# Side-by-side weight halves: 512-column matmuls in the token-major panels of a hybrid encoder layer

### Which function is being tuned?

```python
def _layer(x, past, params):
    ...
    xn = _rmsnorm(x, norm1_w)
    proj = xn @ w_in
    q, k, v, f_raw, z, xbc, dt_raw, g_att, g_ssm = _split_proj(proj)
    q = _rmsnorm(q.reshape(b, T, N_HEADS_ATT, HEAD_DIM), q_norm_w)
    k = _rmsnorm(k.reshape(b, T, N_HEADS_ATT, HEAD_DIM), k_norm_w)
    ...
    y = y.reshape(b, T, D_INNER) * jax.nn.silu(z.astype(f32))
    ...
    merged = (jax.nn.sigmoid(g_att) * (att.reshape(b, T, ATT_WIDTH) @ w_pa)
              + jax.nn.sigmoid(g_ssm) * (y_ssm @ w_pb))
    x = x + merged @ w_out
    h = _rmsnorm(x, norm2_w)
    x = x + jnp.square(jax.nn.relu(h @ w_up)) @ w_down
    new_state = (k, v, logf.astype(x.dtype), conv_new, h_new.astype(x.dtype))
    return x, new_state
```

### What was edited?

The high and low weights of a panel become the two halves of one tile. In token-major panels one matmul of 512 columns moves both halves against the high operand, into a whole bank (high by high in the first 256 columns, high by low in the second); the low operand's pass stays at 256 columns, into the first half, and the two kinds alternate. The two halves are added when the tile is emptied: ScalarE copies the first half, VectorE adds the second to it and only then frees the bank (for the output, VectorE adds both to the residual). The square of HeadNormTm and the tanh of SiluTm, which read the bank before, now read the sum in SBUF, one tile later; SiluTm has three stage buffers instead of two and one tanh buffer instead of two, and stores a tile one step later.

```diff
-        self.whi = [ctx.enter_context(nc.sbuf_tensor(f"w_hi{b}", [P, KB * PW], F32R)) for b in range(2)]
-        self.wlo = [ctx.enter_context(nc.sbuf_tensor(f"w_lo{b}", [P, KB * PW], F32R)) for b in range(2)]
+        self.pairs = [ctx.enter_context(nc.sbuf_tensor(f"w_pair{b}", [P, 2, KB * PW], F32R)) for b in range(2)]
+        self.whi, self.wlo = ([pair[:, h, :] for pair in self.pairs] for h in range(2))
...
+        self.both = [x[:].rearrange("p h (k m) -> p h k m", k=KB) for x in core.pairs]
...
+    def low_half(self, n, rows):
+
+        return self.bank(n, rows, 2 * PW)[:, PW:2 * PW]
...
+        if self.panels[j][0] and self.panels[j][2].DUAL:
+            tokens, bank, both = slice(t * P, (t + 1) * P), self.bank(n, P, 2 * PW), self.both[j % 2]
+            passes = [(x, k) for k in range(KB) for x in ((self.hi,) if n in self.running else (self.hi, self.lo) if k < KB - 1 else (self.lo, self.hi))]
+            for c in range(part * len(passes) // parts, (part + 1) * len(passes) // parts):
+                x, k = passes[c]
+                first, end = c == 0, c == len(passes) - 1
+                if x is self.hi:
+                    ins = self.nc.tensor.matmul(bank.rearrange("p (h m) -> p h m", h=2), x[:, k, tokens], both[:, :, k, :], start=first, stop=end)
+                else:
+                    ins = self.nc.tensor.matmul(bank[:, 0:PW], x[:, k, tokens], wh[:, k, :], start=first, stop=end)
+            if part == parts - 1:
+                ins.then_inc(self.full, 1)
+            return
         factors = ((self.hi, wh), (self.hi, wl)) if n in self.running else ((self.hi, wh), (self.hi, wl), (self.lo, wh))
         passes = [(x, w, k) for k in range(KB) for x, w in factors]
...
@@ class CopyTm
-            s.nc.scalar.activation(self.stage[0:rows_of(t), t, :], s.bank(n, rows_of(t), PW), ACT.Copy).then_inc(s.free, 1)
+            s.nc.scalar.activation(self.stage[0:rows_of(t), t, :], s.bank(n, rows_of(t), PW), ACT.Copy).then_inc(self.copied, 1)
 
     def dve(self, dve, i, n):
-        pass
+        s = self.stream
+        for k, t in s.mine(self, n):
+            x = self.stage[0:rows_of(t), t, :]
+            dve.wait_ge(self.copied, (i * self.per + k) * (NT + 1) + t + 1)
+            s.nc.vector.tensor_tensor(x, s.low_half(n, rows_of(t)), x, ALU.add).then_inc(s.free, 1)
...
@@ class HeadNormTm
+    def previous(self, i, n):
+
+        return self.tiles(i, n - 1) if n else []
+
+    def last_place(self, i, k):
+
+        s = self.stream
+        return max(s.position(i, tile) for n in range(s.slots) for tile, kk, t in self.tiles(i, n) if kk == k)
...
+        for tile, k, t in self.previous(i, n):
+            m, u = rows_of(t), self.before(i, k, t)
+            s.wait_free(act, i, tile)
+            if u:
+                act.wait_ge(self.summed, u)
+            s.nc.scalar.activation(self.sq[0:m, :], self.stage[k % 2][0:m, t, :], ACT.Square).then_inc(self.squared, 1)
         for n, k, t in self.tiles(i, n):
             q, m, x = i * self.per + k, rows_of(t), k % 2
-            u = self.before(i, k, t)
             if t == 0 and q > 1:
                 act.wait_ge(self.turned, self.CACHED + (q - 1) * self.GROUPS)
                 if x and q > 1:
                     act.wait_ge(self.stored, 32 * (q // 2))
             s.wait_full(act, i, n)
             s.nc.scalar.activation(self.stage[x][0:m, t, :], s.bank_of(i, n, m, PW), ACT.Copy).then_inc(self.copied, 1)
-            if u:
-                act.wait_ge(self.summed, u)
-            s.nc.scalar.activation(self.sq[0:m, :], s.bank_of(i, n, m, PW), ACT.Square).then_inc(s.free, 1)
...
+        for tile, k, t in self.previous(i, n):
+            q, m = i * self.per + k, rows_of(t)
+            if t == 0 and q >= 2:
+                dve.wait_ge(self.scaled, q - 1)
+            dve.wait_ge(self.squared, self.before(i, k, t) + 1)
+            v.tensor_reduce(self.ss[k % 2][0:m, t * self.HEADS:(t + 1) * self.HEADS], self.sq[0:m, :].rearrange("p (h d) -> p h d", d=HD),
+                            AX.X, ALU.add).then_inc(self.summed, 1)
+        for tile, k, t in self.tiles(i, n):
+            m, x = rows_of(t), self.stage[k % 2][0:rows_of(t), t, :]
+            dve.wait_ge(self.copied, self.before(i, k, t) + 1)
+            if s.made_early(i, tile):
+                dve.sem_inc(s.free, 1)
+            else:
+                v.tensor_tensor(x, s.low_half(tile, m), x, ALU.add).then_inc(s.free, 1)
         for k in self.complete(i, n - 1):
             q, ss = i * self.per + k, self.ss[k % 2][:]
             dve.wait_ge(self.summed, self.whole(i, k))
             v.tensor_scalar(ss, ss, 1.0 / HD, EPS, ALU.mult, ALU.add).then_inc(self.meaned, 1)
-        for tile, k, t in self.tiles(i, n):
-            q, m = i * self.per + k, rows_of(t)
-            if t == 0 and q >= 2:
-                dve.wait_ge(self.scaled, q - 1)
-            s.wait_free(dve, i, tile)
-            v.tensor_reduce(self.ss[k % 2][0:m, t * self.HEADS:(t + 1) * self.HEADS], self.sq[0:m, :].rearrange("p (h d) -> p h d", d=HD),
-                            AX.X, ALU.add).then_inc(self.summed, 1)
         for k in self.complete(i, n - 2):
             q, x = i * self.per + k, k % 2
             stage = self.stage[x][:].rearrange("p t (h d) -> p (t h) d", d=HD)
             dve.wait_ge(self.rooted, q + 1)
-            dve.wait_ge(self.copied, self.whole(i, k))
+            dve.wait_ge(s.free, len(s.banks) + i * s.slots + self.last_place(i, k) + 1)
...
@@ class SiluTm
-    RING = 2
+    RING = 3
...
+    def number(self, i, k, t):
+        return (i * self.per + k) * (NT + 1) + t
+
+    def previous(self, i, n):
+
+        s = self.stream
+        i, n = (i, n - 1) if n else (i - 1, s.slots - 1)
+        return [(i, n, self.number(i, k, t)) for k, t in s.mine(self, n)] if i >= 0 else []
+
+    def finish_act(self, act, i, n, u):
+        s = self.stream
+        m = rows_of(u % (NT + 1))
+        s.wait_free(act, i, n)
+        if u:
+            act.wait_ge(self.made, u)
+        s.nc.scalar.activation(self.tanh[0:m, :], self.stage[u % self.RING][0:m, :], ACT.Tanh, scale=0.5).then_inc(self.tanhed, 1)
+
     def act(self, act, i, n):
         s = self.stream
+        for ii, nn, u in self.previous(i, n):
+            self.finish_act(act, ii, nn, u)
         for k, t in s.mine(self, n):
-            u, m = (i * self.per + k) * (NT + 1) + t, rows_of(t)
+            u, m = self.number(i, k, t), rows_of(t)
             if u >= self.RING:
                 act.wait_ge(self.stored[u % self.RING], 16 * (u // self.RING))
             s.wait_full(act, i, n)
-            if u >= 2:
-                act.wait_ge(self.made, u - 1)
-            s.nc.scalar.activation(self.tanh[u % 2][0:m, :], s.bank(n, m, PW), ACT.Tanh, scale=0.5).then_inc(self.tanhed, 1)
-            s.nc.scalar.activation(self.stage[u % self.RING][0:m, :], s.bank(n, m, PW), ACT.Copy).then_inc(s.free, 1)
+            s.nc.scalar.activation(self.stage[u % self.RING][0:m, :], s.bank(n, m, PW), ACT.Copy).then_inc(self.copied, 1)
+
+    def finish_dve(self, dve, u):
+        m = rows_of(u % (NT + 1))
+        x = self.stage[u % self.RING][0:m, :]
+        dve.wait_ge(self.tanhed, u + 1)
+        self.stream.nc.vector.scalar_tensor_tensor(out=x, in0=self.tanh[0:m, :], scalar=1.0, in1=x, op0=ALU.add, op1=ALU.mult).then_inc(self.made, 1)
 
     def dve(self, dve, i, n):
         s = self.stream
         for k, t in s.mine(self, n):
-            u, m = (i * self.per + k) * (NT + 1) + t, rows_of(t)
+            u, m = self.number(i, k, t), rows_of(t)
             x = self.stage[u % self.RING][0:m, :]
-            dve.wait_ge(self.tanhed, u + 1)
-            s.wait_free(dve, i, n)
-            s.nc.vector.scalar_tensor_tensor(out=x, in0=self.tanh[u % 2][0:m, :], scalar=1.0, in1=x,
-                                             op0=ALU.add, op1=ALU.mult).then_inc(self.made, 1)
+            dve.wait_ge(self.copied, u + 1)
+            s.nc.vector.tensor_tensor(x, s.low_half(n, m), x, ALU.add).then_inc(s.free, 1)
+        for _, _, u in self.previous(i, n):
+            self.finish_dve(dve, u)
...
-        for k, t in self.stream.mine(self, n):
-            self.store(sp, (i * self.per + k) * (NT + 1) + t)
+        for _, _, u in self.previous(i, n):
+            self.store(sp, u)
...
@@ class ResidualTm
-            s.nc.vector.scalar_tensor_tensor(out=x, in0=s.bank(n, rows_of(t), PW), scalar=0.5, in1=x, op0=ALU.mult, op1=ALU.add).then_inc(s.free, 1)
+            s.nc.vector.scalar_tensor_tensor(out=x, in0=s.bank(n, rows_of(t), PW), scalar=0.5, in1=x, op0=ALU.mult, op1=ALU.add).then_inc(self.added, 1)
+            dve.wait_ge(self.added, k * (NT + 1) + t + 1)
+            s.nc.vector.scalar_tensor_tensor(out=x, in0=s.low_half(n, rows_of(t)), scalar=0.5, in1=x, op0=ALU.mult, op1=ALU.add).then_inc(s.free, 1)
...
```

More of the change, by code:

```diff
@@ L518 @@
 class CopyTm:
+    DUAL = True
     def __init__(self, sem, name, per, to_prompt, to_running, stage, norm):
```

(17 more changed lines are left out.)

### Where does the old version spend its time?

One profiled execution on the slowest core, in us unless ns is written; L12 is line 12 of the kernel. 1 busy time (PEld: TensorE's weight loads), 2 busy tenths in 40 slices (PEclk: granted clock), 3 DMA queues, 4 the chain that ended last, 5 costly groups with the idle time before them and its releaser, 6 DMA issues. The chain is left out here.

```text
span 2789.2 us, 47734 instructions
## 1 busy us (share of the span) xinstructions
PE 2712.2 (97%) x18742; PEld 2639.8 (95%) x18742; DVE 1573.4 (56%) x2970; ACT 1005.6 (36%) x2305; POOL 208.4 (7%) x307
## 2 busy tenths in 40 slices
PE   8999989999999999989999999999999999999999
PEld 8999989999998999978999889999999999999999
DVE  6345536656656567548998746454463344434434
ACT  5334336566566566543343332112231111111110
POOL 0000000000000000005555510000000000000000
PEclk9999999999999999999999999999999999999999
DMA  5342353343333244228888854433121111111112
GB/s 175 129 139 78 112 152 114 97 117 112 100 103 118 81 121 128 80 87 192 210 199 212 210 157 132 138 107 134 62 96 49 53 49 46 46 46 46 46 57 98
DMA packets 326655, 308.73 MB, mean 111 GB/s; under 512 B 66528, under 2 KB 283104, under 8 KB 326304
## 3 DMA queue, kind: packets, MB, share of 16 engines
q1 hardware_dynamic: 326432, 305.69, 37.6%
HBM read 218.32 MB, written 87.28 MB: 110 GB/s over the span
## 5 line engine op out<-in xcount | busy, mean ns | idle before, releaser
L512 PE MATMUL banks<-xn_hi,w_hi 128*128 128x352 f32 x1152 | 380.0, 330 | 11.9 <-ACTq L447 7.3
L509 PE MATMUL banks<-w_hi,xn_hi 128*128 128x256 f32 x1376 | 388.8, 287 | 1.0 <-PEq L106 1.0
L509 PE MATMUL banks<-w_lo,xn_hi 128*128 128x256 f32 x1376 | 383.6, 283 | 0.0
L512 PE MATMUL banks<-xn_hi,w_lo 128*128 128x352 f32 x1152 | 379.4, 329 | 0.0
L512 PE MATMUL banks<-xn_lo,w_hi 128*128 128x352 f32 x1152 | 379.3, 329 | 0.0
L509 PE MATMUL banks<-w_hi,xn_lo 128*128 128x256 f32 x1216 | 344.7, 283 | 0.0
L509 PEld LDWEIGHTS banks<-w_hi,xn_hi 128*128 128x128 f32 x1376 | 260.9, 190 | 2.6 <-issue 1.6
L509 PEld LDWEIGHTS banks<-w_lo,xn_hi 128*128 128x128 f32 x1376 | 261.2, 190 | 0.1
L2025 PE MATMUL banks<-mlp_uhi,w_hi 128*128 128x352 f32 x768 | 248.6, 324 | 0.0
L2025 PE MATMUL banks<-mlp_uhi,w_lo 128*128 128x352 f32 x768 | 247.7, 323 | 0.0
L2025 PE MATMUL banks<-mlp_ulo,w_hi 128*128 128x352 f32 x768 | 247.7, 322 | 0.0
(11 more groups left out here) (299 smaller groups left out, 6029.1 us busy)
## 6 DMA issues: line engine op xcount, KB each, us to landing
w_raw<-in_w_in SPq DMA_DIRECT2D x43, 1024.0 KB, 5.6
scratch_xbc<-att_co SPq DMA_DIRECT2D x32, 512.0 KB, 2.8
ssd_ab<-scratch_acum SPq DMA_DIRECT2D x64, 256.0 KB, 6.2
br_g<-scratch_gates SPq DMA_DIRECT2D x72, 176.0 KB, 4.3
w_raw<-in_w_up SPq DMA_DIRECT2D x9, 1024.0 KB, 5.7
scratch_gates<-hand_tanh SPq DMA_DIRECT2D x48, 176.0 KB, 5.7
att_k<-scratch_k_hi SPq DMA_DIRECT2D x64, 128.0 KB
scratch_z<-att_z_stage SPq DMA_DIRECT2D x64, 128.0 KB, 2.0
```

The lines of the kernel that those rows point to most:

```text
L509: ins = self.nc.tensor.matmul(self.bank(n, P, PW), x[:, k, t * P:(t + 1) * P], w[:, k, :], start=first, stop=end)
L512: ins = self.nc.tensor.matmul(self.bank(n, P, TT), w[:, k, m * P:(m + 1) * P], x[:, k, r * TT:(r + 1) * TT], start=first, stop=end)
```

### How long did it take before?

| what | value |
|---|---|
| median of 3 runs | 2787.2 us |
| the profiled execution | 2791.14 us |
| its span | 2789.2 us |
| TensorE matmul busy | 2712.2 us (97%), 18742 matmuls |
| VectorE busy | 1573.4 us (56%) |
| ScalarE busy | 1005.6 us (36%) |
| granted TensorE clock, mean | 0.991 |

### Faster or slower?

Change in run time: +0.4%.

The change makes the kernel slower: 2797.9 us median (2796.7 to 2798.5, 5 runs) against 2785.8 us (2784.3 to 2788.4, 5 runs), a ratio of 1.004 with a 95% interval of 1.003 to 1.0051, or 12 us. The profiled executions lie closer together (spans of 2789.2 and 2795.2 us), because the one of before was itself 5 us above its median.

The account below looks back on a forecast made before the run. TensorE was taken to bound the kernel where the change acts. 2787 us less 23 for joined pairs, plus 5 (2 for VectorE passes and ends of stages, 3 for attention waits), gave 2769 us, range 2759 to 2784.

Parts of the forecast that it names:

- TensorE bounds the kernel: Where the change acts: TensorE busy almost without a gap in q/k/v and output projections, z panels filling its time between softmax steps.
- the 287 ns of a row are a latency, not a price: Matmuls of 256 columns: the profile's mean is 287 ns, but successive starts in q/k/v are 0.120 us apart.
- Saving per pair: Token-major projections and z: a 512-column pass takes 0.225 us against 0.240 a pair; 14 ns times 1664 pairs, 23 us.
- the added VectorE passes mostly hide, at a price of 2 us: Emptying of every tile: adds of 0.4 us mostly hide behind 2.7 us of TensorE time; 2 us including ends of stages.
- The 3 us that were set aside for a shorter filling between softmax steps: Attention: z tiles hold some 8 of the 23 us; shorter filling lengthens some waits for scaled probabilities, taking off 3 us.
- a way to a loss: Attention's z tiles: longer way delays exponentials and scalings, 29 us of new waits outweigh 23, giving 2793 us; slower given 0.11.

### Why was the prediction wrong?

The forecast was 2769 us, 18 under the 2787 from which it started; the kernel came out 12 us slower. The main cause: each tile's second half needs a pass of 0.42 us on VectorE (0.34 us from start to start), and these passes lengthen the queue that TensorE waits for. With all of them left out the kernel took 2777.2 us, with them 2797.9: they cost 20 us. What the wide matmuls save, with the new order of the emptying, is 9 us, as measured with the adds left out. 9 saved and 20 paid are the 12 us lost, within the intervals.

- That TensorE bounds the kernel and that the 287 ns of a row are a latency, not a price: right. The starts lay 120 ns apart before, and 351.9 ns for a wide and a narrow pass after.
- Saving per pair, forecast as 14 ns from the difference between passes of 256 and 352 columns: a step that was mis-sized. Measured are 359.3 - 351.9 = 7.4 ns, or 1664 x 7.4 ns = 12 us for the kernel instead of 23. A narrow pass costs 359.3 / 3 = 119.8 ns, so a wide one costs 351.9 - 119.8 = 232.1. From 352 columns (159.5 ns) to 512 it is (232.1 - 159.5) / 160 = 0.454 ns a column, more than the 0.41 between 256 and 352 from which the forecast had drawn its line. Nearly all of a pass is its width: 159.5 / 352 and 232.1 / 512 are both 0.453 ns a column, and 119.8 / 256 is 0.468.
- The Trainium skill, page TensorE: Matmul & The Clock Gate, section "Wait — 56ns, not 53.3ns?", gives back-to-back matmuls at the 2.4 GHz clock a fixed cost of about 2.5 ns each, beside their columns. By that figure I estimate 1664 x 2.5 ns = 4 us for this change. The trace shows 7.4 ns a pair, three times as much but half of the forecast; the measurement decides.
- That the added VectorE passes mostly hide, at a price of 2 us: the step that failed, and the one that turned the sign; they cost 20. They hide from the banks: no row after shows a matmul of the projections waiting for the bank of a tile. They don't hide from VectorE's queue. In attention the reciprocal of the softmax sums, and the maximum that the next exponentials need, stood behind three convolution passes of 1.3 us and two z passes before, and TensorE already waited up to 3.0 us for what follows from them; a pass more per z tile moved the reciprocal by 0.66 us at one such place, 4.47 against 3.81 us from the same convolution pass, and TensorE's wait there from 3.00 to 3.64 us. With only the 72 z adds left out the kernel took 2781.1 us, ratio 0.9988 to before: they alone cost 14.5 us. With passes of the same shape in their place that wait for nothing and free nothing it took 2791.2 us: 10.9 of these 14.5 come with the bare time in the queue. The adds of q/k/v and the output cost the other 5.6 us; when they too were left out, TensorE's wait for the output's normalised rows fell from 4.5 to 1.5 us and that for the turned low parts from 8.0 to 6.3.
- What a share of busy time hides: VectorE was 56% busy over the span, but when it came to that maximum ahead of TensorE's three longest waits in attention (3.2 to 3.6 us after), it had worked without a gap for 7.4 to 8.3 us. Ahead of three shorter waits (1.8 to 2.0 us) it had stood idle for ScalarE's copy instead.
- The 3 us that were set aside for a shorter filling between softmax steps: about right. With the wide passes cut back into narrow ones, and all else as changed, the waits for scaled probabilities were 27.1 us instead of 29.3, 2.2 us shorter.
- The prediction had named a way to a loss: the longer way of a z tile through ScalarE and VectorE delays the softmax, with 72 x 0.4 = 29 us of new waits for z alone. The direction and the place were right, and the size was twice what z cost. Of the two engines it was mainly VectorE's time. It was given too small a chance.
- Not foreseen in the sum: the order in the opening of q/k/v. ScalarE now makes three squares before three copies; a step there takes 4.96 us instead of 3.94, and the first wait of the transposes for the scaled stage grew from 1.21 to 3.39 us, of which 3.01 stay with the adds left out. Behind this wait the clock was 0.91 between 66 and 86 us after, where it was 1.00 before. The longer wait and the lower clock behind it agree in size with the 3 us that separate the 9 us measured from the 12 us of shorter matmuls; that it is the whole difference is argued, not shown by a run of its own. Where the 9 us lie is not settled either: by the ratios z kept (1.0018 - 0.9988) x 2786 = 8.4 of them and q/k/v and the output 0.6, each known to some 4 us.
- Of the 14.5 us of the z adds, TensorE's waits for scaled probabilities show 29.3 - 22.0 = 7.3. Most of the rest is the clock, which stood at its lower level for longer when the waits were longer. The two profiled executions have the same 17078 matmuls, and TensorE was busy for 2705.2 us with the z adds and for 9.3 us less without them (its busy time and matmuls come first in the row):

```profile
PE 2695.9 (97%) x17078; PEld 2540.9 (91%) x17078; DVE 1625.1 (58%) x3106; ACT 1012.6 (36%) x2305; POOL 207.6 (7%) x307
```

In the first TensorE stood at 1.2 GHz for 58 us, in the second for 38. Since executions differ in this by chance, the mean over all runs counts: a granted clock of 0.9896 with the z adds (5 runs), 0.9907 with the passes that wait for nothing (6 runs), 0.9921 without (10 runs) and 0.992 in the kernel before (15 runs). From 0.9896 to 0.9921 I estimate 0.0025 x 2790 = 7 us, or 6 when a pass at the lower level is taken at its measured 1.8 times instead of twice the time (below). With the 7.3 us of waits that makes up nearly all of the 14.5. No run held the clock fixed, so this split is an estimate.

With z put back as before and q/k/v and output changed, the kernel took 2790.3 us, still 0.18% slower than before. So leaving z out of the change would have mended most of the loss and not made a gain.

### What carries over to other kernels?

Joining matmuls saves only what a pass costs beside its columns: measure it as start-to-start time at the widths that will stand there, and don't draw a line through two narrower ones. Work that is moved to an engine with a low busy share is free only where no one waits for that engine: look at the timeline at TensorE's longest waits and see whether the engine that ends them has a gap. Two runs size such a trade before it is built out: one with the added work left out, and one with a pass of the same shape that waits for nothing. Count the clock too: here, by estimate, longer waits of TensorE cost about as much again in slower matmuls behind them.

### What did the hardware show that was not expected?

- A pass of 512 columns cost 232 ns and one of 352 columns 159.5 ns in undisturbed stretches at a granted clock of 1.00, both 0.453 ns a column, where one of 256 cost 119.8 ns, 0.468 a column.
- After TensorE's longer waits in attention the granted clock often fell, but not always: after the change it fell behind the waits of 3.64, 3.58 and 3.23 us, while in the kernel without z adds it fell behind one of 2.88 us and stayed at 1.00 behind those of 3.00 and 2.58. Windows of TensorE (busy us, matmuls, clock, DMA share, GB/s), after:

```profile
550.00:570.00 20.00, 16.77 (x85) 0.83 0.35 102
680.00:700.00 20.00, 18.05 (x104) 0.91 0.43 132
```

About the same stretches in the kernel without z adds:

```profile
545.00:565.00 20.00, 17.43 (x108) 1.00 0.47 144
680.00:700.00 20.00, 18.99 (x123) 1.00 0.45 138
```

In the kernel without z adds TensorE's wait in the first of these ended at 560.3 us, and the clock stayed at 1.00 until 575 us as well. A value of 0.83 over 20 us means that a third of the stretch ran at 1.2 instead of 2.4 GHz. In the first stretch TensorE had stood still for 3.2 us (after). Behind it wide passes started at 567.30, 567.94, 568.58 and 569.22 us: a wide and a narrow pass took 0.64 us at the lower level, 1.8 times the 0.35 us of the full clock. In the profile of before, the clock was 0.91 in the first of these stretches and 1.00 in the second. Over the whole span the mean clock was 0.991 before, 0.990 after and 0.993 without z adds.
